# A hybrid decoder step on eight cores: the products into the new SSD states contract over 64 and 8 rows instead of over all 72

### Which function is being tuned?

```python
decay_to_end = jnp.exp(a_cum[..., -1:] - a_cum)
chunk_states = jnp.einsum('bclgn,bcgel,bclgep->bcgepn', Bc, decay_to_end, xdt)
chunk_decay = jnp.exp(a_cum[..., -1])

def step(h, inp):
    dec, st = inp
    return h * dec[..., None, None] + st, h

h_last, h_prev = lax.scan(step, h_init, (...))
```

### What was edited?

`new_states` takes both spare banks first. Then the product for the prompt reads rows 0 to 63 of `b_tok` and `x_end` alone, and the product for the sample rows 64 to 71 alone, one directly behind the other. As the other rows are no longer read, `open_mixer` drops the zeros of blocks 4 and 5 and keeps those of block 3, which another product (L1226, `state_part`) reads.

```diff
             def new_states(g):
                 wait_read(pe, ("x_t", g, MY_BLOCK))
                 for e in range(2):
+                    take_spare(pe, ("new_state", g, e))
+                for e, rows in enumerate((slice(0, OWN), slice(OWN, MINE))):
                     key = ("new_state", g, e)
-                    take_spare(pe, key)
-                    pe.matmul(spare(key)[:, :], b_tok[0:MINE, g % 2, MY_BLOCK + e, :], x_end[:, :]).then_inc(is_full(key), 1)
+                    pe.matmul(spare(key)[:, :], b_tok[rows, g % 2, MY_BLOCK + e, :], x_end[rows, :]).then_inc(is_full(key), 1)
...
             def open_mixer():
                 wait_attended(dve)
                 dve.wait_ge(sem("stored_kv"), 64)
-                dve.memset(b_tok[OWN:P, :, 3:5, :], 0.0)
-                dve.memset(b_tok[0:OWN, :, 5, :], 0.0).then_inc(sem("b_padded"), 1)
+                dve.memset(b_tok[OWN:P, :, 3, :], 0.0).then_inc(sem("b_padded"), 1)
```

### Where does the old version spend its time?

How to read it: one execution, slowest core, us unless ns; L and a number is a source line. 1 busy time by engine, 2 the same in 40 slices (tenths; PEclk the granted TensorE clock), 3 DMA queues, 4 the chain that set the end, 5 groups by cost and what they waited for, 6 DMA issues and landing times.

```text
span 459.0 us, 12722 instructions; the slowest of 8 cores (453.6 to 459.0 us)
## 1 busy us (share of the span) xinstructions
PE 433.8 (95%) x5511; PEld 324.7 (71%) x5511; DVE 222.6 (48%) x376; ACT 144.2 (31%) x298; POOL 95.8 (21%) x172
## 2 busy tenths in 40 slices
PE   0999799999999999999999999999998999997997
PEld 0986598889768877778997859656664566566654
DVE  1985436777887653856497475563501101010100
ACT  3562626564634558412423212202100400000000
POOL 2463102012152521401423313313300000000000
PEclk9999899999999999999999999999999999999999
DMA  7997980514054471225414745699999999999991
GB/s 199 303 296 237 307 286 5 184 46 141 2 149 162 130 235 69 78 107 175 170 48 136 246 149 184 182 311 323 303 313 315 333 343 311 313 344 327 327 306 48
DMA packets 27431, 96.85 MB, mean 211 GB/s; under 512 B 3664, under 2 KB 4240, under 8 KB 27120
## 3 DMA queue, kind: packets, MB, share of 16 engines
q1 hardware_dynamic: 25152, 89.84, 60.4%
q0 software_dynamic: 1888, 5.96, 4.7%
q10 hardware_dynamic: 336, 0.24, 0.2%
HBM read 93.41 MB, written 2.61 MB: 209 GB/s over the span
## 4 chain that ended last, share of the span: by engine, by line
PE 83%; issue 2%; DVE 1%; ACT 1%; ACTq 0%
PE product_bank L921 38%; PE product_bank L864 9%; PE product_bank L865 9%; PE product_bank L867 9%; PE spare_bank L1226 3%; PE spare_bank L1213 2%; PE spare_bank L1049 2%; PE spare_bank L1247 2%; PE spare_bank L1238 2%; PE spare_bank L1188 1%; PE spare_bank L1087 1%; PE spare_bank L1056 1%; PE spare_bank L1024 1%; PE spare_bank L1257 1%; PE spare_bank L976 1%
## 5 line engine op out<-in xcount | busy, mean ns | idle before, releaser
L864 PE MATMUL product_bank<-x_hl,w_hi 128*128 128x260 f32 x384 | 106.2, 297 | 13.9 <-DVE x_hl L1675 11.6
L865 PE MATMUL product_bank<-x_hl,w_hi 128*128 128x260 f32 x384 | 101.7, 286 | 0.0
L864 PEld LDWEIGHTS product_bank<-x_hl,w_hi 128*128 128x128 f32 x384 | 73.7, 192 | 20.5 <-issue 16.4
L867 PE MATMUL product_bank<-x_hl,w_lo 128*128 128x260 f32 x384 | 78.3, 285 | 0.0
L865 PEld LDWEIGHTS product_bank<-x_hl,w_hi 128*128 128x128 f32 x384 | 73.6, 192 | 0.9 <-issue 0.7
L921 PE MATMUL product_bank<-w_raw,x_own_t 128*32 128x256 f32 (+1 forms) x1152 | 62.2, 363 | 0.0
L867 PEld LDWEIGHTS product_bank<-x_hl,w_lo 128*128 128x128 f32 x384 | 60.0, 191 | 0.0
L921 PEld LDWEIGHTS product_bank<-w_raw,x_own_t 128*32 128x32 f32 x1152 | 34.4, 110 | 21.9 <-issue 2.6
L1837 DVE SCALAR_TENSOR_TENSOR conv_acc<-conv_src,par,conv_acc 128x523 f32<-128x523 f32 x60 | 48.9, 815 | 2.1
L1668 DVE TENSOR_TENSOR w_lo<-w_raw,w_hi 128x1024 fp32r<-128x1024 f32 x24 | 32.3, 1346 | 31.5 <-ACT w_hi L1313 31.4
L1313 ACT ACTIVATE w_hi<-w_raw 128x1024 fp32r<-128x1024 f32 x24 | 25.4, 1060 | 37.2 <-PE product_bank L867 32.9
(11 more groups left out here) (291 smaller groups left out, 704.8 us busy)
## 6 DMA issues: line engine op xcount, KB each, us to landing
w_raw<-weights SPq DMA_DIRECT2D x108, 512.0 KB, 11.3
mixer_room<-weights SPq DMA_DIRECT2D x23, 512.0 KB, 19.8
w_after<-weights SPq DMA_DIRECT2D x14, 512.0 KB, 19.2
w_in_x<-weights SPq DMA_DIRECT2D x9, 512.0 KB, 19.7
x_in<-weights SPq DMA_DIRECT2D x6, 512.0 KB, 19.3
x_in<-x_t SPq DMA_DIRECT2D x4, 520.0 KB, 10.3
b_t<-weights SPq DMA_DIRECT2D x3, 512.0 KB, 19.9
conv_acc<-weights SPq DMA_DIRECT2D x3, 512.0 KB, 18.6
```

What stands on the lines that cost most here:

```text
L864: pe.matmul(out, w[0], x_hl[:, k, 0, cols], start=start, stop=False)
L865: pe.matmul(out, w[0], x_hl[:, k, 1, cols], start=False, stop=False)
L867: mm = pe.matmul(out, w[1], x_hl[:, k, 0, h * HALF:(h + 1) * HALF], start=False, stop=stop)
```

### How fast was the old version?

| engine | busy us | share of the span | instructions |
|---|---|---|---|
| TensorE matmuls (PE) | 433.8 | 95% | 5511 |
| TensorE weight loads (PEld) | 324.7 | 71% | 5511 |
| VectorE (DVE) | 222.6 | 48% | 376 |
| ScalarE (ACT) | 144.2 | 31% | 298 |
| GpSimd (POOL) | 95.8 | 21% | 172 |

### What was expected?

TensorE was taken to bound the kernel around the pairs. Overlap worth 0.86 us per group, up to 2.6 us from three groups and much of the fourth's lost, gave about 2.2 us off 460.0: 457.8 us, range 455.0 to 461.5.

### What happened to the run time?

New time over old: 1.0052, so slower.

The kernel with the change takes 463.63 us (median of 20 runs, 461.35 to 486.97) against 461.61 us before (median of 20, 458.99 to 503.41). The ratio is 1.0052, with a 95% interval of 1.0037 to 1.0068: slower by 0.5%, about 2.4 us (1.7 to 3.1). The prediction was 457.8 us, and its range ended at 461.5.

The account below looks back on a forecast made before the run.

Parts of the forecast that it names:

- Where the change acts: From 200 to 240 us TensorE, busy all 40.00 us, bounds the kernel; the new-state products, 7.1 us in all, stand in the chain.
- That fewer rows alone change nothing: In the new-state products, reading fewer rows saves nothing since 512 columns still stream; gain must come from running side by side.
- disjoint rows do as disjoint column slices did: New-state pairs overlap like L921's four column slices: 0.86 us instead of 1.72 per pair, 3.4 us in all.
- The way to the other side: At the pairs, rows don't run side by side or shape changes drain the array, some 0.4 us eight times; 463 us.
- the start of 460.0: Whole kernel's time before the change, taken as 460.0 us, the middle of the two lower runs.
- its sum of 2.2 us: Total gain at the end: up to 2.6 us from the first three groups, much of the fourth's 0.86 us lost.
- The discount for the fourth group: Fourth pair, at 319.57 us, starts the stretch where DMA engines are full; much of its 0.86 us will be lost.

### Why was the prediction wrong?

**The main cause.** TensorE's array is used in cuts: as a whole (products over 128 or 72 rows), in halves of the rows, or in smaller parts. The two products of a pair, of 64 and of 8 rows, use it in different cuts, and TensorE neither overlaps products in different cuts nor changes the cut for free. The pair, which comes once for each of four groups of heads, took 2.10 us where two products over all 72 rows had taken 1.72. From the second pair's start to the third's it was 43.84 us against 43.30, 0.54 us more. In a kernel with the second product's rows padded with zeros to 64, so that both use a half of the rows, and all else as in the change, the four instructions of a pair took 1.06 us, that distance fell to 42.77 us, and the kernel ran at 0.9916 of the time before (interval 0.9886 to 0.9947) instead of 1.0052. With 40 rows in the second product the distance was 42.77 us again and the ratio 0.9954 (0.9938 to 0.9971). The mean span of all cores fell alike in the two, by 2.1 and 2.2 us.

**Where the change acts: right.** The argument was that TensorE sets the pace there, because from 200 to 240 us it was busy throughout while the DMA engines had a share of 0.38, and because the products stood in the chain that ended last. What the traces show for the pairs agrees with the kernels' times within their intervals: 1.8 us lost with the change (1.7 to 3.1), 2.4 us gained with 64 rows in each product (2.4 to 5.2) and with 64 and 40 (1.3 to 2.9).

**That fewer rows alone change nothing: wrong, as they change the cut.** The prediction's reason, that the 512 columns still stream, leaves the change of the cut out. With the prompt's product alone cut to 64 rows the distance grew by 0.37 us, with the sample's alone cut to 8 rows by 0.35 us.

**The step that failed: disjoint rows do as disjoint column slices did.** The prediction read from the product of column slices (48 instructions in 2.73 us, 0.057 us each, a quarter of what 256 columns take alone) that four slices run side by side, and carried this over to the pair. But those slices all have one shape, 32 columns each. The pair has two, 64 rows and 8. The carry-over was sound for equal cuts: padded to one half each, or with 40 rows in the second half, the pair did overlap, 1.06 us instead of 1.72. It did not hold for this pair, where the 8-row product's weight load began 1.05 us behind the 64-row product's, and the loader had then been idle for 0.76 us.

**The term that was left out of the sum: the changes of the cut.** With one product cut there are two changes of the cut per group and the distance grows by 0.37 or 0.35 us; with both cut unequally there are three and it grows by 0.54. That is 0.18 us for each. In the pair of equal halves the overlap takes 0.86 us off, two changes put about 0.35 back, and the sum is 0.51 against 0.53 measured. The other two distances test the count. Before the first pair the array is already in another cut, that of the column slices, so that the kernel before pays one change there, and a kernel whose first product is cut to 64 rows has one fewer to add. The table gives the slowest core of each run; its cores agree within 0.02 us.

| rows of the two products | first to second pair, us | second to third, us | third to fourth, us |
|---|---|---|---|
| 72 and 72 (before) | 53.23 | 43.30 | 21.11 |
| 64 and 8 (the change) | +0.33, 2 changes more | +0.54, 3 more | +0.57, 3 more |
| 64 and 72 | +0.20, 1 more | +0.37, 2 more | +0.39, 2 more |
| 72 and 8 | +0.33, 2 more | +0.35, 2 more | +0.38, 2 more |
| 64 and 64 | -0.70, 1 more and the overlap | -0.53, 2 more and the overlap | -0.47, 2 more and the overlap |

In the three kernels without overlap a change costs 0.17 to 0.20 us throughout. The Trainium skill, in TensorEngine Tiling (Array Packing), section Key Properties, states: "Mode switching requires drain: Changing tiling mode (not just tile) drains the TensorE". The trace agrees: where the array goes from 64 rows to 8 and from 8 back to all, the next weight load, which otherwise starts 0.24 us after the last one ended, starts 0.76 us after it. The same page, section Tiling Modes, lists cuts of 128, 64 and 32 rows; that 40 rows behave as 64 and 8 rows do not fits such a list. Which cut the 8 rows get, no run here shows by itself.

**The way to the other side was named.** The prediction gave as its strongest opposite that the rows don't run side by side, or that the change of shape drains the array, at some 0.4 us eight times, for which it had no row, and 463 us in all. That mechanism came true, with another size: about 0.18 us a change and up to three more changes a group, 1.8 us in all by the traces instead of 3.2. That its 463 us lies so near the measured 463.63 is luck: the start of 460.0 was too low and the cost too high. This opposite should have had more weight than a range ending at 461.5 us gave it, as the trace before held a sign of it. The first pair, which follows column slices, took 1.91 us, and the second and third, which follow products on the whole array, 1.72. The 0.19 us between them is the price of one change; the prediction quoted all four times and went on with 1.72.

**The sum.** From the first pair's start to the fourth's it was 117.64 us before and is 119.08 after (the medians of eight cores), 1.44 more; the fourth pair adds 0.33 (2.10 against 1.77). That makes 1.8 us, inside the 1.7 to 3.1 us of the measured ratio. Taking both banks early was not part of the loss: alone it ran at a ratio of 0.9999 (interval 0.998 to 1.0019). Two terms of the forecast were off beside the mechanism. Its start, 460.0 us from the two lower of three runs, was 1.6 us below the 461.61 us of 20 runs. And its sum of 2.2 us does not come out of its terms: three groups at 0.86 us are 2.6 us before any part of the fourth is added, and the prediction does not say what takes 0.4 us off.

**The discount for the fourth group: not tested.** The prediction meant much of the fourth pair's part to be lost where the DMA engines are full. From the fourth pair's start to the end the cores of one run differ by 4.5 us (134.95 to 139.43 before), several times what would have to be seen.

### What carries over to other kernels?

Before splitting a product into parts on disjoint rows or columns, give both parts the same cut, if need be by padding the smaller one with zero rows: the extra rows cost TensorE nothing that showed here (the pairs took 1.06 us with 40 rows in the second product and with 64), while unequal cuts cost the overlap and one change more. Writing the zero rows once is VectorE's. Count the changes of the cut around the pair as well: each took about 0.18 us here, so that a pair of 512 columns, with 0.86 us to win, still paid; by an estimate from these two numbers a pair that can win less than about 0.35 us would not. When a trace before holds the same group of instructions with two different durations, ask what precedes each of them before taking the mean.

### What did the runs show of the hardware?

- Two float32 products of 512 columns on disjoint halves of the rows ran fully side by side: four instructions in 1.06 us, with all four weight loads at the start, where two products over all 72 rows took 1.72 us. That each product is two instructions, one behind the other in program order, did not hinder it.
- Between a product of 64 rows and one of 8 or 72, and between 8 rows and 72 or 128, there was no overlap, of matmuls or of weight loads: the loader was idle for 0.76 us instead of 0.24 us, and each change cost 0.17 to 0.20 us of TensorE's time.
- Products side by side need not have equal numbers of rows: one of 40 rows beside one of 64 took just as long as 64 beside 64 (42.77 us from the second pair to the third in both). One of 8 rows, which starts at the same row 64, did not overlap with 64 (43.84 us). The number of rows between 8 and 40 at which this turns is open.
